# A hybrid encoder layer on eight cores: pair 0's tokens turned by TensorE, odd key weights' high part on GpSimd, closing part reordered

## The chip, the cores and the metric

The kernel runs on all 8 cores of one Trainium2 chip, each with its own 512 of the 4096 tokens; the cores do not talk to each other. The metric is the device time of the slowest core in microseconds (us). The engines are TensorE (PE; PEld is its weight load), VectorE (DVE), ScalarE (ACT), GpSimd (POOL) and SyncE (SP, which here only issues transfers). In what follows the names of the profile are used.

## The reference

One layer of a gated-linear-attention and short-convolution block, then a final norm:

```python
n = rmsnorm(x, norm_w); z = n @ w_in
q, k, v, g_gla, a_low, cb, cc, cu, g_conv = split(z)
log_a = log_sigmoid(a_low @ w_alpha_up + b_alpha) / 16
# state S_t = diag(a_t) S_(t-1) + k_t v_t^T; o_t = q_t^T S_(end of t's chunk of 64)
y_gla = rmsnorm(o, gla_norm_w) * silu(g_gla)
y_conv = cb * causal_conv3(cc * cu) * silu(g_conv)
h = x + concat(y_gla, y_conv) @ w_out
gate = sigmoid(h @ w_ple_gate + b_ple_gate)
out = rmsnorm(h + gate * (p @ w_ple), final_norm_w)
```

## The kernel before

Every core needs the state at the start of its own tokens, so it works through the 3584 tokens ahead of them (zeros where there are none), in 14 pairs of 128-token tiles, from the nearest pair backwards. Pairs 0 to 13 are this prefix; two more pairs are the core's own tokens. Every product of full precision is three matmuls of rounded parts (`three`): high by high, high by low, low by high. So each operand is split: a copy rounded to fp32r is the high part, and a subtraction gives the low part. Names ending in H and L are these parts.

For a prefix pair c the work is:

- `keys(c, t)`: TensorE multiplies the turned tokens (`XTH`, `XTL`, features on the partitions) with the key weights `KAH`, `KAL` (eight tiles k of 128 x 272), 24 matmuls for each of two token tiles t. `keys(c, t, (0,))` is its first half.
- ScalarE takes the squares of the plain tokens for the norm (`x_square`, `x_norm`), reads the keys out (`keys_out`: `k_sb` and `a_rep`), and TensorE turns a_rep (`turn_a`); ScalarE and VectorE split the result `aT` (`a_high`, `a_low`); `logits(c)` multiplies it with the small weight `wup`.
- VectorE cuts the logits (`logit_parts`), ScalarE does the log sigmoid, VectorE sums along the tokens (`scans`, with a state that goes from pair to pair), ScalarE takes the exponential (`decay`, tile `decT`), TensorE turns it (`turn_decay`), VectorE multiplies it into the keys (`decayed_keys`) and splits them (`split_keys`).
- `outer(p, t, fs)`: TensorE adds the outer product of decayed keys and the plain tokens (`XH`, `XL`, from `x_raw`) to M, two banks for each f; 6 matmuls of 512 columns for each f.

So each pair is loaded twice from HBM, once plain (`x_pre`, tile `x_raw`) and once turned by the host (`xt_pre`, tile `xt_raw`), 1 MiB each. After the prefix come M times the value weights, the core's own keys, values and states, the convolution, the output projection, and the gate. In the gate, feature tiles m = 0 to 4 run whole (512 tokens); tiles 5, 6, 7 run in two token halves (288 and 224 columns), so that the first half's final norm and stores lie beside the second half's products.

Every engine runs a list written out by hand, with semaphores between them; an instruction that waits holds up everything behind it on its engine. What touches the change:

- SP's list (lines 389 to 430) issues the loads in order: `vec`, four pieces of turned pair 0, two halves of turned pair 1, `ident`, `up_raw`, two halves of plain pair 0, turned pair 2, plain pair 1, then in turn. Turned pair 3 waits for pair 0's keys. The four pieces of the key weights `ka_raw` are issued from ScalarE's queue (line 1033).
- ScalarE's opening (from line 1034): for each of eight tiles k the copy of `KAH`, with a piece of `XTH` before every second one; then the copy of `wup`, which waits for `up_raw`; then both halves of pair 1's `XTH` (`second_high`); then squares, norm and read-out of pair 0.
- VectorE's opening (from line 1440): `first_split` (low parts of pair 0's `XTL`) and `KAL`; then pair 1's low parts, and so on. From pair 2 on VectorE makes the first half of XTH and ScalarE the second.
- TensorE's opening (from line 742): 20 products of constants into an unused bank (line 740), then `first_keys`, which waits tile by tile, then the keys, turns, logits and outer products of pairs 0 to 2 in a written order; from pair 3 on a loop.
- GpSimd has nothing to do from 2 us until it makes low parts of weights, from about 100 us.
- Closing part: `gate_sigmoid`, `square_out`, `final_scale` and `out_root` on ScalarE (from line 1180), `mix`, `sum_squares` and `scale_out` on VectorE, `out_mean` on TensorE (line 727 the sum, line 733 the last two tiles). Sigmoid needs one function table of ScalarE; Ln and Exp need another (LOG_EXP).

## Time and profile before

| | us |
|---|---|
| the runs shown | 492.5, 494.61, 509.7 |
| their median | 494.61 |
| the profiled execution, its own time | 494.53 |
| its span, slowest core (core 7) | 492.6 |
| spans of cores 0 to 7 | 491.2, 488.6, 490.9, 487.6, 489.7, 487.5, 487.6, 492.6 |

In the profiled execution's slowest core TensorE is busy 96% of the span (matmuls are pipelined, so this is not its peak), ScalarE 53%, VectorE 52%, GpSimd 30%. In the page's 40 slices TensorE is busy nine tenths or more but in the first, second, fourth and last, and the mean granted clock of the core is 0.983. The transfer engines are busy 30 to 90% of the time in the slices up to 160 us, and less afterwards. A row of a timeline gives the start in us, the duration in us, engine, line, operation, output tile <- input tiles, shape, and in brackets the idle time before it with what ended it. A row of a group gives the line, engine, operation, tiles and shapes, the count, busy us and mean ns of one, and idle us.

### The profile page before, as it was taken

How to read it: one execution, taken by the hardware profiler on the slowest of the kernel's cores; microseconds unless marked ns; L12 is line 12 of the kernel's file. 1: busy time of each engine (PE TensorE's matmuls, PEld its weight loads, DVE VectorE, ACT ScalarE, POOL GpSimd, SP SyncE). 2: the span in 40 equal slices, each digit the busy share in tenths (PEclk: the TensorE clock that was granted, in tenths of full speed). 3: DMA queues.
4: the chain of work that ended last, by engine and by line, in shares of the span. 5: the costliest groups of instructions: out<-in, count | busy, mean ns of one | idle time of the engine just before them, and what ended most of it. 6: DMA issues, size and time to landing. Idle time of an engine off the chain costs nothing.

```text
span 492.6 us, 7159 instructions; the slowest of 8 cores (487.5 to 492.6 us)
## 1 busy us (share of the span) xinstructions
PE 473.1 (96%) x2806; PEld 417.8 (85%) x2806; DVE 256.6 (52%) x375; ACT 263.5 (53%) x463; POOL 146.1 (30%) x81
## 2 busy tenths in 40 slices
PE   8597999999999999999999999999999999999994
PEld 8495888999999998788898798989898888888894
DVE  3467798898999986634405204054613111105645
ACT  3558688887777764756103322382742232455365
POOL 1000000002111111894000333528394577733300
PEclk9788999999999999999999999999999999999998
DMA  7977366765564206210001227422222332333004
GB/s 215 302 276 252 112 239 248 258 214 213 215 214 171 86 1 249 97 44 2 1 1 44 85 86 221 164 87 86 85 87 85 100 115 86 85 107 107 2 0 172
DMA packets 15714, 64.24 MB, mean 130 GB/s; under 512 B 1632, under 2 KB 3904, under 8 KB 11712
## 3 DMA queue, kind: packets, MB, share of 16 engines
q1 hardware_dynamic: 15104, 62.65, 37.6%
q10 hardware_dynamic: 576, 1.11, 0.8%
q8 instruction: 23, 0.38, 0.3%
q14 instruction: 11, 0.09, 0.1%
HBM read 61.67 MB, written 2.10 MB: 129 GB/s over the span
## 4 chain that ended last, share of the span: by engine, by line
PE 75%; DVE 10%; ACT 6%; DMA 4%; issue 3%; SPq 2%; POOL 1%; DVEq 0%; ACTq 0%
PE bank L504 23%; PE bank L505 23%; PE bank L506 23%; DMA x_raw<-x_pre_dram 3%; DVE sig L1230 3%; DVE res L1230 1%; DVE XL L1230 1%; DVE XTL L1230 1%; ACT sig L1186 1%; PE bank L572 1%; ACT out_sq L1194 1%; DVE cum L1310 1%; DMA w_raw<-w_tiles_dram 1%; ACT WH L852 1%; PE bank L552 1%
## 5 line engine op out<-in xcount | busy, mean ns | idle before, releaser
L447 POOL TENSOR_TENSOR WL<-w_raw,WH 128x1024 fp32r<-128x1024 f32 x40 | 98.5, 2471 | 224.7 <-ACT WH L852 224.6
L504 PE MATMUL bank<-NH,WH 128*128 128x512 f32 (+2 forms) x240 | 80.7, 336 | 1.1 <-POOL NL L447 1.1
L505 PE MATMUL bank<-NL,WH 128*128 128x512 f32 (+2 forms) x240 | 80.3, 334 | 0.0
L506 PE MATMUL bank<-NH,WL 128*128 128x512 f32 (+2 forms) x240 | 80.1, 334 | 0.0
L504 PE MATMUL bank<-KAH,XTH 128*128 128x272 f32 x224 | 67.3, 301 | 7.0 <-DVE XTL L1230 4.2
L506 PE MATMUL bank<-KAH,XTL 128*128 128x272 f32 x224 | 66.5, 297 | 0.0
L505 PE MATMUL bank<-KAL,XTH 128*128 128x272 f32 x224 | 66.5, 297 | 0.0
L852 ACT ACTIVATE WH<-w_raw 128x1024 fp32r<-128x1024 f32 x40 | 41.8, 1057 | 30.7 <-DMA w_raw<-w_tiles_dram 30.6
L504 PEld LDWEIGHTS bank<-KAH,XTH 128*128 128x128 f32 x224 | 44.1, 197 | 8.6 <-DVE XTL L1230 4.4
L504 PEld LDWEIGHTS bank<-NH,WH 128*128 128x128 f32 x240 | 45.2, 188 | 6.6 <-POOL NL L447 1.3
L506 PEld LDWEIGHTS bank<-NH,WL 128*128 128x128 f32 x240 | 45.2, 188 | 4.9
L505 PEld LDWEIGHTS bank<-NL,WH 128*128 128x128 f32 x240 | 45.3, 189 | 4.7
L504 PE MATMUL bank<-XH,KDH 128*128 128x512 f32 x112 | 47.0, 420 | 0.9 <-DVE XL L1230 0.9
L505 PE MATMUL bank<-XL,KDH 128*128 128x512 f32 x112 | 44.7, 399 | 0.0
L505 PEld LDWEIGHTS bank<-KAL,XTH 128*128 128x128 f32 x224 | 44.2, 197 | 0.4
L506 PE MATMUL bank<-XH,KDL 128*128 128x512 f32 x112 | 44.5, 398 | 0.0
L506 PEld LDWEIGHTS bank<-KAH,XTL 128*128 128x128 f32 x224 | 44.0, 197 | 0.0
L1230 DVE TENSOR_TENSOR XTL<-xt_raw,XTH 128x1024 fp32r<-128x1024 f32 (+1 forms) x30 | 34.2, 1142 | 12.9 <-ACT XTH L852 12.7
L1230 DVE TENSOR_TENSOR XL<-x_raw,XH 128x1024 fp32r<-128x1024 f32 x28 | 38.4, 1377 | 0.1
L447 POOL TENSOR_TENSOR NL<-xo,NH 128x514 fp32r<-128x514 f32 x8 | 11.8, 1480 | 75.4 <-ACT NH L852 75.4
L865 ACT ACTIVATE squares<-x_raw 128x1024 bf16<-128x1024 f32 x28 | 29.5, 1053 | 0.5
L504 PE MATMUL bank<-HH,WH 128*128 128x512 f32 (+2 forms) x88 | 29.6, 336 | 0.0
(172 smaller groups left out, 967.9 us busy)
## 6 DMA issues: line engine op xcount, KB each, us to landing
w_raw<-w_tiles_dram SPq DMA_DIRECT2D x40, 512.0 KB, 3.5
x_raw<-x_pre_dram SPq DMA_DIRECT2D x13, 1024.0 KB, 5.0
xt_raw<-xt_pre_dram SPq DMA_DIRECT2D x12, 1024.0 KB, 5.4
xo<-x_own_dram SPq DMA_DIRECT2D x2, 1028.0 KB, 8.5
own_tok<-x_tok_dram SPq DMA_DIRECT2D x2, 1024.0 KB, 8.6
wv_raw<-w_v_dram SPq DMA_DIRECT2D x1, 2048.0 KB, 11.6
res<-x_own_dram SPq DMA_DIRECT2D x1, 2048.0 KB, 12.4
ka_raw<-w_ka_dram ACTq DMA_DIRECT2D x4, 272.0 KB, 7.1
```

What stands on the lines that cost most here:

```text
L447: pool.tensor_tensor(out_ap, raw_ap, hi_ap.bitcast(F32), ALU.subtract).then_inc(done, 1)
L504: nc.tensor.matmul(out_ap, hi, rhs_hi, start=start, stop=False)
L505: nc.tensor.matmul(out_ap, hi, rhs_lo, start=False, stop=False)
L506: return nc.tensor.matmul(out_ap, lo, rhs_hi, start=False, stop=stop)
L552: mm = nc.tensor.transpose(bank[0:UP, t * P:t * P + P], a_rep[:, t], ident[:])
L572: mm = nc.tensor.transpose(bank[:, at:at + P], decT[:, f, t * P:t * P + P], ident[:])
L852: return nc.scalar.activation(out_ap, in_ap, ACT.Copy, **kw)
L865: nc.scalar.activation(squares[:], x_raw[p % 4][:, t], ACT.Square, accum_out=ssq[:, t:t + 1]).then_inc(x_sq, 1)
L1186: last_read(nc.scalar.activation(sig[m % 2][:, cols], bank[:, 0:cols.stop - cols.start], ACT.Sigmoid, bias=vec[:, V_BG + m:V_BG + m + 1]), ...
L1194: nc.scalar.activation(out_sq[m % 2][:, cols], res[:, m, cols], ACT.Square).then_inc(h2_sq, 1)
L1230: return nc.vector.tensor_tensor(out_ap, a, b, op)
L1310: nc.vector.tensor_tensor_scan(here[:, f, 1:PAIR + 1], z_min[:, f], loga[:, f], start, ALU.add, ALU.subtract).then_inc(scanned, 1)
```

## The change

- **Loads.** Pair 0's turned tokens are not loaded any more. The plain tokens of pair 0 come in four pieces (`x_raw_first`, the host has arranged the pieces one after another), each followed by a piece of the key weights, all on SP's queue, with `ident` ahead of them. Pair 1's turned halves, `up_raw`, turned pair 2 and plain pair 1 follow in that order.
- **Turning.** TensorE turns each piece with four transposes (`turn_first(i)`) into banks 0 to 3; ScalarE makes XTH from the bank (`first_high`), VectorE the low part from the bank (`first_split`). The first keys go piece by piece (`first_keys(i)`), each behind the next piece's turn. `x_square`, `x_high`, `x_low` and `outer` of pair 0 read the pieces' layout.
- **Key weights.** GpSimd makes KAH of the odd tiles k, ScalarE that of the even ones. VectorE makes KAL of both tiles of a piece and then the piece's low part.
- **Pair 1's high part** moves from ScalarE to VectorE (`xt_high(1, half)`); the copy of `wup` goes behind pair 0's read-out. ScalarE's half of pair 2's high part (`xt_high(2)`) is new; VectorE made both halves.
- **Order.** The hand-written order of pairs 0 to 2 changes on TensorE, ScalarE and VectorE; outer(0) comes later and in one piece.
- **Closing part.** ScalarE loads LOG_EXP and makes the first half's root directly after the sigmoid of tile 5's second half; that tile's square and scale come after the sigmoid of tile 6. VectorE squares the second halves of tiles 6 and 7 (`last_square`). ScalarE makes the second root before the last two scales. TensorE's idle products in the closing part go from 8 to 4 and stand ahead of tile 7's sum alone.

The diff, cut to its core (... where lines are left out; the changed bank numbers, semaphores, layouts of pair 0 in `x_square`, `x_high`, `x_low` and the host's arranging are as told above):

```diff
@@ -387,17 +390,16 @@
             sp.dma_start(vec[:], vectors).then_inc(vec_loaded, 16)
+            sp.dma_start(ident[:], eye).then_inc(eye_loaded, 16)
+            first_tokens = x_pre[0].rearrange("p t c -> p (t c)").rearrange("p (i t c) -> p i t c", i=4, t=2)
             for i in range(4):
                 k = slice(2 * i, 2 * i + 2)
-                sp.dma_start(xt_raw[0][:, k], xt_pre[0, :, k]).then_inc(xt_first[i], 16)
+                sp.dma_start(x_raw_first[:, i], first_tokens[:, i]).then_inc(x_first[i], 16)
+                sp.dma_start(ka_raw[:, k], w_ka[:, k]).then_inc(ka_first[i], 16)
             for half in range(2):
                 k = slice(4 * half, 4 * half + 4)
                 sp.dma_start(xt_raw[1][:, k], xt_pre[1, :, k]).then_inc(xt_second[half], 16)
-            sp.dma_start(ident[:], eye).then_inc(eye_loaded, 16)
             sp.dma_start(up_raw[:], w_up).then_inc(up_loaded, 16)
-            for t in range(2):
-                sp.dma_start(x_raw[0][:, t], x_pre[0, :, t]).then_inc(x_first[t], 16)
             load_xt(2)
             load_x(1)
...
+            pool.wait_ge(vec_loaded, 16)
+            for k in range(1, KT, 2):
+                pool.wait_ge(ka_first[k // 2], 16)
+                pool.tensor_scalar(KAH[:, k], ka_raw[:, k], vec[:, V_NORM + k:V_NORM + k + 1], None, ALU.mult).then_inc(
+                    ka_hi_odd, 1)
...
+            def turn_first(i):
+                name = f"xT{i}"
+                bank = fill(name)
+                pe.wait_ge(x_first[i], 16)
+                for k in range(2):
+                    for t in range(2):
+                        at = k * PAIR + t * P
+                        mm = nc.tensor.transpose(bank[:, at:at + P], x_raw_first[:, i, t, k * P:k * P + P], ident[:])
+                done(mm, name)
+            def first_keys(i):
+                wait_read(pe, f"xT{i}")
+                for k in range(2 * i, 2 * i + 2):
                     pe.wait_ge(ka_lo, k + 1)
-                    pe.wait_ge(first_lo, k // 2 + 1)
...
-                    if (m, half) == (KT - 2, 1):
+                    if (m, half) == (KT - 1, 1):
                         pe.wait_ge(out_rstd, 1)
                         idle(ps[USES["fstat0"][0]], END_IDLE)
...
             pe.wait_ge(memsets, 2)
-            idle(ps[3], WARM_UP)
+            idle(ps[7], WARM_UP)
             pe.wait_ge(memsets, 3)
-            idle(ps[3], FIRST_IDLE)
-            pe.wait_ge(first_hi, 1)
-            idle(ps[3], SHORT_IDLE)
-            first_keys()
-            keys(1, 0)
-            keys(1, 1, (0,))
+            pe.wait_ge(eye_loaded, 16)
+            turn_first(0)
+            idle(ps[7], SHORT_IDLE)
+            for i in range(4):
+                if i < 3:
+                    turn_first(i + 1)
+                first_keys(i)
+            keys(1, 0, (0,))
             turn_a(0)
-            keys(1, 1, (1,))
+            keys(1, 0, (1,))
             logits(0)
+            keys(1, 1)
             keys(2, 0)
-            keys(2, 1)
             turn_decay(0)
+            keys(2, 1, (0,))
             turn_a(1)
-            outer(0, 0, (0,))
+            keys(2, 1, (1,))
             logits(1)
-            outer(0, 1, (0,))
-            keys(3, 0)
+            outer(0, 0, (0, 1))
+            outer(0, 1, (0, 1)).then_inc(m_used, 1)
+            turn_decay(1)
+            keys(3, 0, (0,))
             turn_a(2)
-            turn_decay(1)
-            outer(0, 0, (1,))
+            keys(3, 0, (1,))
             logits(2)
-            outer(0, 1, (1,)).then_inc(m_used, 1)
             keys(3, 1)
-            outer(1, 0, (0, 1))
+            outer(1, 0, (0,))
             turn_decay(2)
             for p in range(FIRST_FULL, NPRE):
-                if p > FIRST_FULL:
-                    outer(p - LAG, 0, (0,))
-                else:
-                    outer(p - LAG, 1, (0,))
+                outer(p - LAG, 0, (0,) if p > FIRST_FULL else (1,))
                 turn_a(p)
                 if p > FIRST_FULL:
                     outer(p - LAG, 0, (1,))
-                    outer(p - LAG, 1, (0,))
-                    logits(p)
-                    outer(p - LAG, 1, (1,)).then_inc(m_used, 1)
-                else:
-                    outer(p - LAG, 1, (1,)).then_inc(m_used, 1)
-                    logits(p)
+                outer(p - LAG, 1, (0,))
+                logits(p)
+                outer(p - LAG, 1, (1,)).then_inc(m_used, 1)
...
             def first_high(i):
-                act.wait_ge(xt_first[i], 16)
+                bank = wait_filled(act, f"xT{i}")
                 k = slice(2 * i, 2 * i + 2)
-                copy(XTH[0][:, k], xt_raw[0][:, k]).then_inc(first_hi, 1)
-            def second_high(half):
-                act.wait_ge(xt_second[half], 16)
...
             def xt_high(p):
+                if p == 2:
+                    act.wait_ge(xt_lo, 2)
...
-            for i in range(4):
-                k = slice(2 * i, 2 * i + 2)
-                act.dma_start(ka_raw[:, k], w_ka[:, k]).then_inc(ka_first[i], 16)
...
-            for k in range(KT):
-                if k % 2 == 0:
-                    first_high(k // 2)
-                act.wait_ge(ka_first[k // 2], 16)
+            for i in range(4):
+                k = 2 * i
+                act.wait_ge(ka_first[i], 16)
...
-            act.wait_ge(up_loaded, 16)
-            copy(wup[:], up_raw[:]).then_inc(up_hi, 1)
-            second_high(0)
-            second_high(1)
+                first_high(i)
...
+            act.wait_ge(up_loaded, 16)
+            copy(wup[:], up_raw[:]).then_inc(up_hi, 1)
...
+            xt_high(2)
...
             for m, half, cols, name in gate_steps():
                 gate_sigmoid(m, half, cols, name)
-                if (m, half) == (KT - 2, 1):
-                    continue
-                if (m, half) == (KT - 1, 1):
-                    nc.scalar.preload_act_table_set(LOG_EXP)
-                    square_out(KT - 2, half, cols)
-                square_out(m, half, cols)
-                if (m, half) == (KT - 1, 1):
-                    final_scale(KT - 2, half, cols)
-                final_scale(m, half, cols)
-                if W_GATE + 5 + m < N_W:
-                    w_high(W_GATE + 5 + m)
                 if (m, half) == (WHOLE_GATES, 1):
                     nc.scalar.preload_act_table_set(LOG_EXP)
                     out_root(0)
-            out_root(1)
+                elif (m, half) == (WHOLE_GATES + 1, 1):
+                    square_out(WHOLE_GATES, half, cols)
+                    final_scale(WHOLE_GATES, half, cols)
+                elif (m, half) == (KT - 1, 1):
+                    nc.scalar.preload_act_table_set(LOG_EXP)
+                    out_root(1)
+                    final_scale(KT - 2, half, cols)
+                    final_scale(KT - 1, half, cols)
+                else:
+                    square_out(m, half, cols)
+                    final_scale(m, half, cols)
+                if W_GATE + 5 + m < N_W:
+                    w_high(W_GATE + 5 + m)
...
-                tt(XTL[0][:, k], xt_raw[0][:, k], XTH[0][:, k].bitcast(F32), ALU.subtract).then_inc(first_lo, 1)
+                bank = ps[USES[f"xT{i}"][0]]
+                last_read(tt(XTL[0][:, k], bank[:].rearrange("p (k c) -> p k c", k=2), XTH[0][:, k].bitcast(F32),
+                             ALU.subtract), f"xT{i}")
...
             for k in range(KT):
                 if k % 2 == 0:
-                    first_split(k // 2)
-                dve.wait_ge(ka_hi, k + 1)
+                    dve.wait_ge(ka_hi, k // 2 + 1)
+                else:
+                    dve.wait_ge(ka_hi_odd, k // 2 + 1)
...
-            xt_low(1, 0)
-            xt_low(1, 1)
+                if k % 2 == 1:
+                    first_split(k // 2)
+            for half in range(2):
+                xt_high(1, half)
+                xt_low(1, half)
...
+            a_low(0)
             xt_high(2, 0)
             xt_low(2, 0)
-            a_low(0)
-            xt_high(2, 1)
+            logit_parts(0)
             xt_low(2, 1)
-            logit_parts(0)
+            scans(0)
             make_halo_diag()
             x_low(0, 0)
-            scans(0)
-            xt_high(3, 0)
             decayed_keys(0)
             split_keys(0)
             a_low(1)
             x_low(0, 1)
             logit_parts(1)
+            xt_high(3, 0)
             xt_low(3, 0)
             scans(1)
             xt_low(3, 1)
+            decayed_keys(1)
+            split_keys(1)
             a_low(2)
             xt_high(4, 0)
-            decayed_keys(1)
-            split_keys(1)
             logit_parts(2)
             x_low(1, 0)
+            scans(2)
             xt_low(4, 0)
-            scans(2)
             xt_low(4, 1)
             x_low(1, 1)
...
+            def last_square(m, cols):
+                dve.wait_ge(h2_made, step_count(m, 1))
+                dve.wait_ge(acc_made, sum_count(min(m - 2, KT - 3), 1))
+                tt(out_sq[m % 2][:, cols], res[:, m, cols], res[:, m, cols], ALU.mult).then_inc(h2_sq, 1)
...
             for m, half, cols, name in gate_steps():
                 mix(m, half, cols, name)
-                if m < KT - 2:
-                    sum_squares(m, half, cols)
                 if (m, half) == (WHOLE_GATES, 1):
                     scale_out(0, 0)
                     scale_out(0, 1)
+                elif (m, half) == (WHOLE_GATES + 1, 1):
+                    sum_squares(WHOLE_GATES, half, cols)
+                    last_square(m, cols)
+                elif (m, half) == (KT - 1, 1):
+                    last_square(m, cols)
+                elif m < KT - 2:
+                    sum_squares(m, half, cols)
```

## Rows read from the trace of the kernel before

**Rows 1.** The page, its first line.

```profile
span 492.6 us, 7159 instructions; the slowest of 8 cores (487.5 to 492.6 us)
```

**Rows 2.** TensorE's waits, 0 to 70 us: total us, times, longest us.

```profile
PE bank L504 <- DVE XTL L1230: 4.2, 3, 3.0
PE bank L504 <- DVE KAL L1233: 2.7, 1, 2.7
PE bank L552 <- ACT a_rep L852: 2.1, 2, 1.9
```

**Rows 3.** Stretches: length, busy us and (instructions) of PE PEld DVE ACT POOL, clock, DMA, GB/s.

```profile
15.00:20.00 5.00, 4.58 (x24) 4.58 (x24) 2.30 (x5) 1.52 (x4) 0.00 (x0) 0.66 0.98 312
20.00:25.00 5.00, 1.99 (x10) 1.78 (x10) 2.78 (x3) 4.29 (x6) 0.00 (x0) 0.74 0.96 338
25.00:30.00 5.00, 5.00 (x26) 5.00 (x26) 1.92 (x2) 2.16 (x9) 0.00 (x0) 0.58 0.94 320
30.00:35.00 5.00, 5.00 (x42) 5.00 (x41) 3.53 (x5) 2.28 (x3) 0.00 (x0) 1.00 0.48 172
...
40.00:45.00 5.00, 3.70 (x12) 2.75 (x13) 3.45 (x6) 4.41 (x11) 0.00 (x0) 0.78 0.97 308
```

**Rows 4.** Timeline, 15 to 24 us: the last first piece, and pair 1's keys.

```profile
15.24 0.63 ACT L852 ACTIVATE XTH<-xt_raw 128x512 fp32r<-128x512 f32 x1 [0.18 <-DMA xt_raw<-xt_pre_dram]
...
16.52 0.91 DVE L1233 SCALAR_TENSOR_TENSOR KAL<-ka_raw,vec,KAH 128x272 fp32r<-128x272 f32 x2
...
23.24 0.60 PE L504 MATMUL bank<-KAH,XTH 128*128 128x272 f32 x1 [3.01 <-DVE XTL L1230]
```

**Rows 5.** One tile's transfers: plain pair 0's two halves; turned pair 2 (min/median/max).

```profile
L400 SPq DMA_DIRECT2D x_raw<-x_pre_dram x2: 709/1290/1872, 8.4 to 10.3; - x2
...
DMA to landing us min/median/max: 13.9/14.2/14.5
...
L361 SPq DMA_DIRECT2D xt_raw<-xt_pre_dram x1: 735/735/735, 11.0 to 11.0; - x1
...
DMA to landing us min/median/max: 15.8/15.8/15.8
```

**Rows 6.** GpSimd's groups; VectorE's gate products, 440 to 470 us (ns min/median/max).

```profile
L447 POOL TENSOR_TENSOR NL<-xo,NH 128x514 fp32r<-128x514 f32 x8 | 11.8, 1480 | 75.4 <-ACT NH L852 75.4
...
L444 POOL CAST MEAN_V<-mean_v 128x128 fp32r<-128x128 f32 x1 | 0.3, 290 | 0.0
...
L1230 DVE TENSOR_TENSOR sig<-sig,ple_sb x5: 691/2407/2427, 443.9 to 467.0; 128x512 f32<-128x512 f32 x5
```

**Rows 7.** VectorE's groups by form, 20 to 52 us.

```profile
L1230 DVE TENSOR_TENSOR XTL<-xt_raw,XTH 128x1024 fp32r<-128x1024 f32 x6 | 7.2, 1220 | 4.6 <-ACT XTH L852 4.5
...
L1247 DVE CAST XTH<-xt_raw 128x1024 fp32r<-128x1024 f32 x3 | 2.1, 686 | 2.1 <-DMA xt_raw<-xt_pre_dram 2.0
```

**Rows 8.** VectorE alone, one stretch: length, busy us (instructions), clock, DMA share, GB/s.

```profile
26.80:60.20 33.40, 25.19 (x39) 0.91 0.58 196
```

**Rows 9.** ScalarE's timeline, 37 to 42 us: decay(0), pair 1's square, last read-out.

```profile
37.87 0.64 ACT L965 ACTIVATE decT<-cum 128x512 f32<-128x512 f32 x1 [0.30 <-DVE cum L1310]
38.41 1.04 ACT L865 ACTIVATE squares<-x_raw 128x1024 bf16<-128x1024 f32 x1
...
41.22 0.31 ACT L852 ACTIVATE a_rep<-bank,rstd 128x48 f32<-128x48 f32 x1
```

**Rows 10.** TensorE's timeline, 60 to 65 us: turn_a(3).

```profile
64.06 0.38 PE L552 MATMUL bank<-ident,a_rep 128*96 128x128 f32 x2
```

**Rows 11.** Timeline of the end, 474 to 492.7 us.

```profile
482.57 0.55 PE L727 MATMUL bank<-acc,mean_d 128*128 128x224 f32 x2
...
483.37 0.39 DVE L1230 TENSOR_TENSOR sig<-sig,ple_sb 128x224 f32<-128x224 f32 x1
...
485.43 1.02 PE L733 MATMUL bank<-out_sq,mean_d 128*128 128x224 f32 x4 [0.53 <-ACT out_sq L1194]
...
487.40 2.16 DVE L1230 TENSOR_TENSOR res<-res,r_out 128x448 f32<-128x448 f32 x3 [1.51 <-ACT r_out L1206]
```

More of the change, by code:

```diff
@@ L67 @@
 WHOLE_GATES = 5
[L69 to L72 removed]
+WARM_UP, SHORT_IDLE = 20, 4
+END_IDLE = 4
 def whole(m):
@@ L102, in psum_uses @@
             order += [("q0", 4), ("q1", 5)]
-        order += [(f"k{c}{t}", 4 + t) for t in range(2) if c not in (1, 2)] + [(f"aT{c}", 6), (f"z{c}", 6)]
+        order += [(f"k{c}{t}", 4 + t) for t in range(2) if c != 1] + [(f"aT{c}", 6), (f"z{c}", 6)]
         if c == STAT_PERIOD:
```

56 lines of the change are left out of this document (34 added, 22 removed).

## The prediction

> **What bounds the kernel now.** The page comes first: the slowest core spans 492.6 us, the quickest 487.5 [rows 1]. The profiled execution took 494.53 us, so 1.9 us lie around the span; the median of the runs shown is 494.61, the same for this purpose. TensorE is busy 96% of the span, so an edit can only take away its idle time, its time at the lower clock, or the end. Next I read TensorE's waits in the first 70 us: 4.2 us on the low parts XTL, 2.7 on the low key weights KAL, 2.1 on a_rep [rows 2]. Then the stretches: the granted clock averages 0.66 from 15 to 20 us and 0.58 from 25 to 30, against 1.00 from 30 to 35; between the two levels (1.2 and 2.4 GHz) 26 matmuls fit into 5 us instead of 42, so a low stretch of 5 us loses 16 x 0.12 = 1.9 us of work. From 40 to 45 it is low again, after the wait on a_rep [rows 3]. The three waits (9.0 us) and three low spells (1.9 each) waste some 15 us of the slowest core's opening, and that is where this change works; from 64 us on nearly no wait is left, so what is gained before it should reach the end.
>
> What sets the opening is the order of landing. The last first-pair piece is taken up at 15.24, its KAL is done at 16.52 + 0.91 = 17.4, and pair 1's keys wait until 23.24 for their XTL, since ScalarE first waits for up_raw, queued behind pair 1 [rows 4]. Plain pair 0 lands at 10.3 + 13.9 = 24.2, and only then pair 2's turned tokens, at 11.0 + 15.8 = 26.8 [rows 5].
>
> **The transfers.** The change drops the turned copy of pair 0 (1 MiB) and loads the plain copy in its place. What must land before pair 0's keys is the same 2.2 MB plus the small ident, so I keep 15.2 us for it. Pair 1 is not moved. Pair 2 moves into the place where plain pair 0 landed: the bytes ahead of it are the same, so 24.2 in place of 26.8. Each later piece moves up by one place too. The price of a gain here is 2.6 us, read off [rows 5].
>
> **First keys.** TensorE adds 16 transposes; they lie in its waits for the pieces. ScalarE loses four KAH copies and TensorE now waits for its copy out of the bank rather than for a transfer. After the last landing the same four steps follow as before (KAH, high part, KAL, low part), so pair 0's operands are ready at 17.4 as now, and its last 12 matmuls end near 19.2. GpSimd makes the odd KAH. No row shows this operation: the nearest below is its 128x128 cast, 0.29 us, the nearest above its two-input subtraction of 128x514, 1.48 us. By columns the latter gives 1.48 x 272/514 = 0.78, which I take, as it multiplies by a scalar and is more than a cast [rows 6]. It starts at the same landing as ScalarE's KAH of the even tile, and on VectorE the even tile's KAL, 0.91/2 = 0.46 us [rows 4], goes first, so it costs nothing; at 1.48 it would cost some 0.5. VectorE takes over both high parts of pair 1: two casts of 0.69 and two low parts of 1.22, 3.8 us [rows 7], so it is free near 17.4 + 3.8 = 21.2, but for the small low parts of wup and of pair 0's aT. Pair 2 lands at 24.2: some 2 us of cover for all of these edits. Pair 1's first half is ready at 17.4 + 0.69 + 1.22 = 19.3, so its keys follow pair 0's with no wait, instead of at 23.24 [rows 4].
>
> There is a row against the GpSimd edit. VectorE's 128x512 product in the gate stage takes 2.41 us in the median and 0.69 at its shortest; the long ones stand beside a running GpSimd subtraction [rows 6]. The Trainium skill (SBUF — State Buffer, section SBUF: two separate sides) says that the two share a port pair as an exclusive lock, also when a VectorE operation has two SBUF inputs and the GpSimd operation reads SBUF. By that rule each KAL can be held by the KAH beside it, some 0.5 us on the last tile; without the rule it is nothing. Inside those 2 us of cover both give the same sum; in a core whose pair 2 lands early the rule costs 0.5.
>
> **From pair 2 to the loop.** Now VectorE's queue is behind the landing. From its high part of pair 2 to the scans of pair 2 it was busy 25.2 us in the window 26.8 to 60.2 [rows 8]. That window holds three things that the new order puts elsewhere: a low part of pair 4, behind the scans (1.2); the second high part of pair 2, on ScalarE (0.7); and the small low part of aT, ahead of the landing (estimated 0.4). So the list is 22.9 us long, and from 24.2 it ends at 47.1 if VectorE never waits. It will wait: logit_parts(0) now stands behind pair 2's first half, which delays decay(0) to about 30.8 (24.2 + 0.69 + 1.22, about 4 for the logit parts, the other low part and the scans, and 0.64 for the exponential [rows 9]), then ScalarE's square, norm and two read-outs (38.41 to 41.53, 3.1 us [rows 9]) put a_rep of pair 1 at 33.9, its turned copy and aT near 34.5, where VectorE has waited 1.1; and by the same reckoning the turned decay of pair 1 comes 0.3 and logits(2) 0.4 late. With about a tenth at each of the nine other hand-overs I take 2.7 in all, so the scans end at 49.8. Then come decay(2), 0.64, and again square, norm and two read-outs, 3.1 us [rows 9]: a_rep of pair 3 at 53.5. Nothing on TensorE is later: from 19.3 its 144 key matmuls (18.0 us at 0.125), 36 outer products of 512 columns (8.5 at 0.235, scaled by width) and an estimated 2.5 of small ones end at 48.3. So turn_a(3) comes at 53.5.
>
> Before, turn_a(3) ran at 64.06 [rows 10], with six outer products of pair 1 done that the new order puts after it: 6 x 0.235 = 1.4. Like for like that is 62.6, so the opening gains 62.6 - 53.5 = 9.1 us on the slowest core. A quick core, 5.1 us ahead now, has its plain pair 0 earlier too and meets TensorE's own 48.3; it gains less, near 7, and stays ahead. The slowest core decides.
>
> **Low clock.** The new order still has waits: about 1.7 us before the last first keys, and 0.6 to 1.1 each near 28, 31, 33, 50 and 53 us. The old low spells came after waits of 1.9 to 3.0 us [rows 2, 3]. A low spell at 17 to 21 us is covered by the landing of pair 2; one near 35, where TensorE has work without end, costs 1.9. I count half of that, 1.0.
>
> **The end.** ScalarE goes to LOG_EXP directly after the sigmoid of (5,1) and back 1.8 us sooner, so the last sigmoid no longer waits for a table: it can start when the product ends, near 482.55, not after 482.89 as the second of a pair. VectorE then does mix(7,1), 2 x 0.39, behind two operations for tiles 5 and 6, and squares in place of ScalarE, 0.39 more: 484.4. TensorE has one pair of sums left in place of two, half of 1.02, after its four idle products: 485.1. Log and root keep their 0.95 (486.45 to 487.40), so the last scalings start at 486.0 in place of 487.40: 1.4 us [rows 11]. The two final scalings moved behind the root (0.9) lie beside the first of VectorE's three scalings, which last 2.16 in all; without that cover the gain is 0.5. The shorter idle run costs nothing while the clock stays up.
>
> **Sum.** 494.5 - 9.1 - 1.4 + 1.0 = 485.0 us.
>
> **The rivals.** (1) The forecast with its own bounds, 483 to 487: the landing differs by a microsecond, no low spell or a full one. 0.47. (2) Better, 480 to 483: the worst core is luckier in its transfers. In its quickest core the opening already ends 5.1 us earlier [rows 1]; if pair 2 lands by 22.5 everywhere and VectorE never waits, turn_a(3) comes at 22.5 + 22.9 + 3.7 = 49.1 and the time is near 480. For it: nothing in the program differs between cores. Against: the worst of eight counts. 0.22. (3) Worse, 487 to 491: VectorE waits more than 2.7 us because each link waits for another engine, and two low spells follow; 2 us of waits and two spells of 1.9 instead of 1.0 make 485.0 + 2 + 2.8 = 489.8. For it: chains of three engines, five waits close together. 0.21. (4) The first landing merely moves: the pieces of plain tokens wait for TensorE's transposes and ScalarE's queue, and pair 2 comes no earlier. Then only the end and the skipped wait on up_raw remain, 491 to 496. 0.06. (5) Slower: all loads of the opening now go through SP's queue, where the key weights, half of the first bytes, went through ScalarE's. If one queue moves only half as fast with pieces of 2 KB per partition, the first 2.2 MB land some 13 us later and the time passes 497; it decides against the change when that landing comes 10 us later. Against it: from 20 to 25 us SP's queue alone kept the transfer engines 96% busy at 338 GB/s [rows 3]. 0.04.
>
> **How the numbers follow.** The likeliest case gives 485.0. The range 480.5 to 490.5 leaves out the lowest part of (2), the top of (3), and (4) and (5), under 0.2. A difference of 2%, 9.9 us, is about what a measurement of this kernel can tell from no change, so the border lies at 484.7: faster holds (2) and somewhat under half of (1), 0.42; slower the far part of (5), 0.02; the same 0.56.
>
> **What would show it.** Right: pair 1's keys start by 20 us, XTH of pair 2 near 24, turn_a(3) near 53.5 on the slowest core with VectorE nearly without idle time before it, and one pair of L733 sums after the last square. Wrong: KAL beside GpSimd taking over 1 us with pair 2 landed early; the wait of the first keys growing; or low clock beyond one 5 us stretch after 25 us.

## The result, and the profile after

The changed kernel took 485.52, 487.39 and 487.82 us, the kernel before beside it 492.01 to 494.61; the ratio is 0.988, 95% interval [0.985, 0.990]. Measured once more with more rounds it was 0.987 [0.984, 0.989], with times of 484.9 to 487.6 us. So the change is worth 1.2 to 1.4%, about 6 us, less than 2%. (Executions in which a whole die ran at a lower granted clock are left out on both sides, here and below.) The prediction said 485.0, range 480.5 to 490.5.

The first lines of the page of the changed kernel, from its execution of 487.82 us, then its spans and clocks by core, answer to [rows 1]. PEclk is TensorE's granted clock and DMA the busy share of the transfer engines, both in tenths, in 40 equal slices of the span.

```profile
span 486.0 us, 7178 instructions; the slowest of 8 cores (481.1 to 486.0 us)
...
PEclk9999999999999999999999999999999999999998
DMA  6987457745554208110001227322222332223005
```

```profile
core 0: 486.0 us, clock 0.996
core 1: 481.4 us, clock 0.996
core 2: 482.9 us, clock 0.993
core 3: 484.7 us, clock 0.995
core 4: 482.1 us, clock 0.996
core 5: 481.2 us, clock 0.996
core 6: 482.1 us, clock 0.998
core 7: 481.1 us, clock 0.997
```

The slowest core is now core 0, and it stands alone: six cores end 3 to 5 us ahead of it. In the other two executions of this measurement the slowest was core 5 (483.7) and core 6 (485.6), in the second measurement core 6 or 4. The mean over the cores fell from 489.5 to 482.7. The reader should keep the mean and the slowest core apart, since the slowest core alone is the time.

TensorE's waits in core 0, 0 to 70 us (total us, times, longest us), answer to [rows 2]:

```profile
PE bank L511 <- DVE XTL L1247: 4.0, 3, 1.7
PE bank L544 <- DMA x_raw_first<-x_pre_dram: 2.8, 3, 1.7
PE bank L588 <- ACT decT L986: 1.5, 3, 0.8
PE bank L568 <- ACT a_rep L870: 1.2, 4, 0.5
```

The wait on KAL is gone, and the longest single wait is 1.7 us where it was 3.0. What is left is for transfers, directly (L544) or through VectorE (L511). Next the way to `turn_a(3)`, from core 0's timeline: ScalarE's last first KAH, VectorE's XTH of pairs 1 and 2, and TensorE's turn of pair 3's a_rep in two halves. The rows answer to [rows 4, 5, 10].

```profile
18.89 0.52 ACT L870 ACTIVATE KAH<-ka_raw,vec 128x272 fp32r<-128x272 f32 x1 [2.45 <-DMA ka_raw<-w_ka_dram]
...
22.11 0.69 DVE L1264 CAST XTH<-xt_raw 128x1024 fp32r<-128x1024 f32 x1 [1.06 <-DMA xt_raw<-xt_pre_dram]
...
27.68 0.69 DVE L1264 CAST XTH<-xt_raw 128x1024 fp32r<-128x1024 f32 x1 [0.63 <-DMA xt_raw<-xt_pre_dram]
...
57.30 0.29 PE L568 MATMUL bank<-ident,a_rep 128*96 128x128 f32 x1 [0.47 <-ACT a_rep L870]
57.77 0.32 PE L568 MATMUL bank<-ident,a_rep 128*96 128x128 f32 x1 [0.18 <-ACT a_rep L870]
```

The last key weights landed at 18.9 us, and pair 2's tokens at 27.7; in the slowest core before, core 7, the last first piece was taken up at 15.2 [rows 4], and pair 2 landed at 26.8 [rows 5]. So in the slowest core neither came earlier than before, and its gain lies behind the landing: from pair 2's start to `turn_a(3)` it was 62.6 - 26.8 = 35.8 us before, like for like, and is 57.6 - 27.7 = 29.9 now (57.6 stands for the two halves as if they came together). VectorE's idle time in it was 33.40 - 25.19 = 8.2 us up to the end of pair 2's scans [rows 8]; now, from 27.68 to 53.96, it is 3.3, of which six waits make 2.7 (0.24, 0.16, 1.26, 0.42, 0.33, 0.30) and small gaps the rest. The second half of `turn_a(3)` follows pair 2's start by 30.1 us, and that distance is 30.06 to 30.13 us in all eight cores: one chain, started at different times. Those starts are 22.2 to 25.3 us in the other seven, and in five of them VectorE takes pair 2 up without any wait for its transfer. There it is VectorE's own list of low parts that ends then, with a last wait of 0.2 to 0.8 us for pair 0's aT in it.

The end, from core 0's timeline, answers to [rows 11]:

```profile
477.38 0.45 ACT L1203 ACTIVATE sig<-bank,vec 128x224 f32<-128x224 f32 x1 [0.45 <-PE bank L513]
477.44 0.62 PE L748 MATMUL bank<-acc,mean_d 128*128 128x224 f32 x2
...
478.71 0.39 DVE L1247 TENSOR_TENSOR out_sq<-res 128x224 f32<-128x224 f32 x1
...
479.16 0.64 PE L754 MATMUL bank<-out_sq,mean_d 128*128 128x224 f32 x2
479.84 0.45 ACT L1221 ACTIVATE r_out<-bank,eps 128x224 f32<-128x224 f32 x1 [0.72 <-PE bank L754]
...
480.74 1.39 DVE L1247 TENSOR_TENSOR res<-res,r_out 128x448 f32<-128x448 f32 x2 [0.67 <-ACT r_out L1223]
```

From the start of the last sum to the first last scaling it is 480.74 - 477.44 = 3.30 us, before 4.83: 1.5 us gained. Like for like, `turn_a(3)` came at 57.6 against 62.6, so the opening gave 5.0 (5.9 from the chain, 0.9 lost at the landing). With the end's 1.5 that is 6.5 of the 6.6 us by which the span fell. In the mean over the eight cores the parts are others: pair 2 is taken up at 23.7 instead of 24.8, the way from there to `turn_a(3)` fell from 34.4 (like for like) to 29.9, and with the end's 1.5 this makes 7.2 us, beside 6.8 in the spans. No run undoes the new order behind pair 2 by itself; its share is read from these rows.

### The profile page after: what moved, and what is told of

Same layout as the page of the kernel before. It is cut to its first block, busy times and chain, and to the rows that moved or that the text cites. A ratio compares the mean times of both kernels' runs of the same rounds, so it can differ in the third digit from the quotient of the medians.

```text
span 486.0 us, 7178 instructions; the slowest of 8 cores (481.1 to 486.0 us)
## 1 busy us (share of the span) xinstructions
PE 467.8 (96%) x2814; PEld 412.5 (85%) x2814; DVE 258.6 (53%) x378; ACT 259.7 (53%) x456; POOL 150.2 (31%) x85
## 4 chain that ended last, share of the span: by engine, by line
PE 85%; DVE 4%; DMA 3%; SPq 3%; ACT 2%; issue 2%; POOL 1%; DVEq 0%; ACTq 0%
PE bank L511 26%; PE bank L512 26%; PE bank L513 26%; DMA xt_raw<-xt_pre_dram 3%; PE bank L588 1%; DVE XTL L1247 1%; SPq L401 1%; DVE cum L1332 1%; PE bank L711 1%; PE bank L568 1%; SPq L397 1%; PE bank L577 1%; DVE XL L1247 1%; SPq L402 1%; POOL NL L454 1%
## 5 line engine op out<-in xcount | busy, mean ns | idle before, releaser
L511 PE MATMUL bank<-NH,WH 128*128 128x512 f32 (+2 forms) x240 | 80.7, 336 | 1.1 <-POOL NL L454 1.1
L511 PE MATMUL bank<-KAH,XTH 128*128 128x272 f32 x224 | 65.4, 292 | 4.0 <-DVE XTL L1247 4.0
L513 PE MATMUL bank<-KAH,XTL 128*128 128x272 f32 x224 | 64.6, 288 | 0.0
L870 ACT ACTIVATE WH<-w_raw 128x1024 fp32r<-128x1024 f32 x40 | 41.8, 1056 | 29.6 <-DMA w_raw<-w_tiles_dram 29.5
L511 PEld LDWEIGHTS bank<-NH,WH 128*128 128x128 f32 x240 | 45.2, 188 | 6.5 <-POOL NL L454 1.3
L511 PEld LDWEIGHTS bank<-KAH,XTH 128*128 128x128 f32 x224 | 42.2, 189 | 5.2 <-DVE XTL L1247 3.1
L511 PE MATMUL bank<-XH,KDH 128*128 128x512 f32 x104 | 42.9, 412 | 0.0
L512 PEld LDWEIGHTS bank<-KAL,XTH 128*128 128x128 f32 x224 | 42.1, 188 | 0.4
L513 PEld LDWEIGHTS bank<-KAH,XTL 128*128 128x128 f32 x224 | 42.1, 188 | 0.0
L512 PE MATMUL bank<-XL,KDH 128*128 128x512 f32 x104 | 40.9, 394 | 0.0
L513 PE MATMUL bank<-XH,KDL 128*128 128x512 f32 x104 | 40.9, 393 | 0.0
L1247 DVE TENSOR_TENSOR XL<-x_raw,XH 128x1024 fp32r<-128x1024 f32 x26 | 36.0, 1390 | 0.1
L1247 DVE TENSOR_TENSOR XTL<-xt_raw,XTH 128x1024 fp32r<-128x1024 f32 x26 | 31.4, 1212 | 0.1
L511 PE MATMUL bank<-HH,WH 128*128 128x512 f32 (+2 forms) x88 | 29.6, 336 | 0.0
L513 PE MATMUL bank<-HH,WL 128*128 128x512 f32 (+2 forms) x88 | 29.4, 334 | 0.0
```

Source lines behind the costliest of these rows:

```text
L511: nc.tensor.matmul(out_ap, hi, rhs_hi, start=start, stop=False)
L512: nc.tensor.matmul(out_ap, hi, rhs_lo, start=False, stop=False)
L513: return nc.tensor.matmul(out_ap, lo, rhs_hi, start=False, stop=stop)
L870: return nc.scalar.activation(out_ap, in_ap, ACT.Copy, **kw)
L1247: return nc.vector.tensor_tensor(out_ap, a, b, op)
```

## The experiments

My theory was the prediction's: what lands first sets the start, then one chain through VectorE and ScalarE, and the end is a separate 1.4 us. The rivals: the single queue is slow; the chain's waits come from another place; GpSimd's part costs something.

**One queue or two.** The key weights go back to ScalarE's queue.

```diff
-                sp.dma_start(ka_raw[:, k], w_ka[:, k]).then_inc(ka_first[i], 16)
...
+            for i in range(4):
+                k = slice(2 * i, 2 * i + 2)
+                act.dma_start(ka_raw[:, k], w_ka[:, k]).then_inc(ka_first[i], 16)
```

> The four key weight pieces go back to ScalarE's queue, the rest stays as changed. Queue theory: one queue for all first pieces made them land late and unevenly in the slowest core; then ScalarE's last first-piece KAH starts by 16.3 us in all eight cores (before: 14.1 to 16.3; changed: 13.9 to 18.9), the slowest core's turn_a(3) comes near 54.5 in place of 57.8, and the time falls 2 to 3 us below the changed kernel's 487. Chance theory: landing in one core of eight is late by chance whichever queue issues it; then the spread of that start stays above 3 us and the time stays within 1.5 us of 487.

Measured 488.1 us, ratio 0.989 [0.987, 0.991]. The last first KAH started between 13.5 and 19.6 us over the cores, in the changed kernel between 13.9 and 18.9. Core 4 was late here, and its span the longest, 486.2. But that was not a landing: its last key weights were there by 14.6 us, where GpSimd takes them up. TensorE had waited 3.32 us for the first plain piece, until 11.4, then ran at the lower level, 1.2 GHz, most of the time (granted clock 0.50 from 14 to 17 us, 0.56 from 17 to 20), and ScalarE waited for its turns. So the last KAH's start does not tell the landing in this run, and whether one queue makes it late stays open; the time is no better with two.

**The closing part, undone and alone.** First the closing part of the kernel before in the changed kernel; then the new closing part in the kernel before (the same lines with the signs exchanged).

```diff
-                if (m, half) == (WHOLE_GATES, 1):
-                    nc.scalar.preload_act_table_set(LOG_EXP)
-                    out_root(0)
-                elif (m, half) == (WHOLE_GATES + 1, 1):
-                    square_out(WHOLE_GATES, half, cols)
-                    final_scale(WHOLE_GATES, half, cols)
...
+                if (m, half) == (WHOLE_GATES, 1):
+                    nc.scalar.preload_act_table_set(LOG_EXP)
+                    out_root(0)
+            out_root(1)
```

> The closing part as it was before, the opening as changed. My step: the new closing part is worth 1.4 us, so from the start of the last sum (L727 before, L748 now) to the first last scaling it is 4.8 us again in place of 3.3, and the time is about 1.5 us above the changed kernel. Rival: the stores after the last scaling set the end, so the time stays within 0.3 us. The opening is untouched: from VectorE's high part of pair 2 to turn_a(3) stays 30.1 us in each core, and the landing of the first keys is one more draw of the single queue.

> The kernel before with the new closing part alone. The prediction's 1.4 us for the end: from the start of the last sum to the first last scaling 3.3 to 3.5 us instead of 4.83, and 491.9 to 492.3 us beside 493.3 to 493.6 of the kernel before. Rival: the end is not on the path of the slowest core, because something else ends last; then no difference.

Undone: 487.3 us, 0.987 [0.985, 0.990], no difference to the changed kernel in the time. Yet in its slowest core the last sum starts at 474.84 and the last scaling at 479.65, 4.81 us, as before. Its opening was luckier: no core began pair 2 after 24.2 us. The time of the slowest core alone would have called the closing part worthless; the mean span of a core does show a part of it. Chips differ (489.1 to 490.0 us for the kernel before on three of them), so it is set beside the kernel before on the same chip: it is 6.0 us less here (489.6 to 483.6), 6.7 less in the repeat of the changed kernel (489.1 to 482.4). Alone, where the opening varies less, it shows: 0.997 [0.996, 0.998], and the slowest core's span is 490.5 in the mean of 11 executions against 491.9 of the 14 beside it, 1.4 us. The rows of core 4 of that run (last sum, last scaling) are 3.30 us apart:

```profile
482.00 0.62 PE L727 MATMUL bank<-acc,mean_d 128*128 128x224 f32 x2
...
485.30 2.16 DVE L1230 TENSOR_TENSOR res<-res,r_out 128x448 f32<-128x448 f32 x3 [0.67 <-ACT r_out L1206]
```

**GpSimd's part undone.** ScalarE makes all eight KAH.

```diff
-            pool.wait_ge(vec_loaded, 16)
-            for k in range(1, KT, 2):
-                pool.wait_ge(ka_first[k // 2], 16)
-                pool.tensor_scalar(KAH[:, k], ka_raw[:, k], vec[:, V_NORM + k:V_NORM + k + 1], None, ALU.mult).then_inc(
-                    ka_hi_odd, 1)
...
+                k += 1
+                copy(KAH[:, k], ka_raw[:, k], scale=vec[:, V_NORM + k:V_NORM + k + 1]).then_inc(ka_hi_odd, 1)
```

> All eight KAH on ScalarE again, GpSimd makes none; the rest as changed. If GpSimd held VectorE's port beside it, KAL of the even tile would be shorter here than in the changed kernel, where it takes 0.50 us. My step: GpSimd's copy is hidden; KAL stays 0.50 us, the step from the last KAH of ScalarE to VectorE's high part of pair 2 changes by less than 0.5 us, and the time stays within the spread of the landing, 1.5 us. Rival: GpSimd's 0.96 us is on the path, and the opening gets 0.5 us shorter.

Measured 485.9 us, 0.984 [0.982, 0.987]. Its four executions (485.0 to 487.1) lie among the seven of the changed kernel (484.9 to 487.8), and the mean span of a core is 482.5 here and 482.4 there. So GpSimd's part brings nothing that these runs show. Nor does it cost anything on this path: where neither waits for a transfer, from the start of ScalarE's KAH of the last piece to VectorE's high part of pair 2 it is 7.64 us here (core 2) and 7.65 in the changed kernel (cores 4 and 7). The groups by form, 0 to 25 us of core 0, show what VectorE's KAL takes beside GpSimd's KAH (changed kernel, first fence) and without (this run):

```profile
L1250 DVE SCALAR_TENSOR_TENSOR KAL<-ka_raw,vec,KAH 128x272 fp32r<-128x272 f32 x8 | 4.0, 502 | 11.6 <-ACT KAH L870 11.6
L444 POOL TENSOR_SCALAR KAH<-ka_raw,vec 128x272 fp32r<-128x272 f32 x4 | 3.9, 966 | 14.7 <-DMA ka_raw<-w_ka_dram 14.7
```

```profile
L1247 DVE SCALAR_TENSOR_TENSOR KAL<-ka_raw,vec,KAH 128x272 fp32r<-128x272 f32 x8 | 3.7, 499 | 9.9 <-ACT KAH L865 9.9
```

502 ns against 499. And they do run at the same time: in core 0 GpSimd's last KAH goes from 18.95 to 19.91, VectorE's KAL begins at 19.45.

**One MiB more ahead of pair 2.** A transfer into a tile that nothing reads is put before pair 2's (the tile and its semaphore are left out).

```diff
+            sp.dma_start(spare[:], xt_pre[0]).then_inc(spare_loaded, 16)
             load_xt(2)
```

> One transfer of 1 MiB that nothing uses is put between up_raw and turned pair 2, where plain pair 0 stood before; the rest as changed. Landing theory: turned pair 2 and all behind it land about 2.7 us later, VectorE's high part of pair 2 starts at that landing in every core (25 us or later, in place of 22.2 to 27.7), turn_a(3) follows 30.1 us later as before, and the time rises by 2 to 3 us. Rival: VectorE's own queue sets that start (in five of eight cores of the changed kernel it did), so the later landing is covered and the time rises by less than 1 us.

Measured 489.5 us, 0.992 [0.989, 0.995]. Now VectorE waits for pair 2's transfer in every core, 0.54 to 4.64 us, and takes it up at 25.5 in the mean instead of 23.7; the mean span of a core is only 4.5 us below that of the kernel before beside it (489.6 to 485.0), where the repeat of the changed kernel is 6.7 below. The distance to `turn_a(3)` stays 30.1. So the start of that chain goes through to the end. One MiB at 338 GB/s [rows 3] is 3.1 us of transfer, and 1.8 of it arrive at pair 2's start: by this estimate the cover ahead of it is some 1.3 us in the mean.

**Later loads held back.** SP issues pair 1's loads, and all behind them, only when the last first piece has landed.

```diff
+            sp.wait_ge(ka_first[3], 16)
             for half in range(2):
                 k = slice(4 * half, 4 * half + 4)
                 sp.dma_start(xt_raw[1][:, k], xt_pre[1, :, k]).then_inc(xt_second[half], 16)
```

> SP issues pair 1's loads, and all behind them, only after the last key weights have landed; nothing else is changed. Theory: the spread of the first landing over the cores (last KAH start 13.9 to 18.9 us in the changed kernel's profile) is competition for memory, part of it from cores that are already loading pair 1; then without those loads the latest core comes forward, to 16 us or less, and the spread shrinks from 5 us to under 2.5. Rival: each core's first landing is set by its own first 2.2 MB; then the spread stays at 3 to 5 us. Either way pair 1 is asked for some 2 us too late after an idle stretch of the transfer engines, so pair 2's high part moves from 22.2 to 27.7 us to about 23 to 28 and the time from 487.6 to 487 to 489.

The last KAH started between 13.6 and 15.2 us: the latest core came forward by 3.7 us and the spread fell from 5.0 to 1.5, as the theory said. The hold costs more behind it: pair 2 is taken up at 25.5 in the mean, 23.7 without the hold. Measured 488.9 us in the mean, ratio 0.990 [0.987, 0.993]. So transfers that are not needed yet do delay the first ones. The stretches of the changed kernel show at what rate each core loads (after length and ScalarE: clock, share of busy transfer engines, GB/s; each core's two rows are 8 to 11 and 11 to 14 us; of the four pairs two are shown, cores 0 and 1, cores 6 and 7):

```profile
core 0: us, ACT busy (x), PEclk, DMA share, GB/s
8.00:11.00 3.00, 1.01 (x2) 1.00 1.03 229
11.00:14.00 3.00, 1.01 (x2) 1.00 0.94 182
...
core 1: us, ACT busy (x), PEclk, DMA share, GB/s
8.00:11.00 3.00, 2.11 (x4) 1.00 0.98 256
11.00:14.00 3.00, 0.93 (x2) 1.00 0.97 212
...
core 6: us, ACT busy (x), PEclk, DMA share, GB/s
8.00:11.00 3.00, 2.01 (x4) 1.00 0.93 197
11.00:14.00 3.00, 1.06 (x3) 1.00 1.05 404
...
core 7: us, ACT busy (x), PEclk, DMA share, GB/s
8.00:11.00 3.00, 1.09 (x3) 1.00 1.00 363
11.00:14.00 3.00, 1.45 (x3) 1.00 1.03 298
```

All these transfer engines are busy, 93 to 105%, and yet a core gets 182 or 404 GB/s. Sum them by neighbours, from 8 to 11 us: cores 0 and 1 have 485, 2 and 3 564 (368 + 196), 4 and 5 562 (385 + 177), 6 and 7 560 (197 + 363). Three pairs have the same sum, shared two to one. The Trainium skill (HBM Reference, section Specifications (TRN2)) says that the two cores of a domain share its bandwidth, and gives 716 GB/s for it; the sums here fit the sharing, but reach 485 to 564 in this stretch and 626 to 704 from 17 to 20 us. From 11 to 14 us the pair of cores 0 and 1 falls to 394, while the others have 564 to 702: that is the pair with the latest core. But core 1 of the same pair had its last key weights at 15.2 us.

The bytes that a core has moved (its rate times the time, in these traces) show the other part. The first loads hold 2.25 MB. With the hold every core has moved 2.2 to 2.3 MB when its last KAH starts. In the changed kernel it is 2.9 to 3.5 MB in the five cores in which ScalarE waits for that piece, so 0.7 to 1.3 MB of the core's own later loads had moved before its last first piece was there. Core 0 had moved 2.25 MB by 15.0 us, the others by 12.0 to 12.5. By this estimate the low rate makes some 3 us of core 0's lateness, and in the 3.9 us from 15.0 to 18.9 it moved 1.1 MB more than the first loads hold.

**The changed kernel again.** Nothing is edited.

> The changed kernel once more, unedited, for the spread of its first landing and of its time, beside the two kernels that hold pair 1's loads. If the late landing of one core in the first profile (last KAH start 18.9 us against 13.9 to 17.3 in the others) is a matter of which core is unlucky in an execution, another core is the latest here, by 1 to 3 us, and the time is again 485.5 to 488; if it belongs to core 0, core 0 is the latest again.

The latest cores were 6 and 7 (18.1 and 18.2 us), not core 0, and from 11 to 14 us this pair had 389 GB/s, the other three 606 to 691. So which core is late changes from execution to execution. In both profiles the latest core is in the pair whose common rate falls, but the fall is not what makes every late landing: core 6 had moved 2.25 MB by 12.0 us, as early as most, and 4.1 MB when its last KAH started at 18.1. Why the rate falls, and why the later loads come through first, is open.

**The squares earlier.** Between the exponential and a_rep ScalarE takes a square, in pair 1 and again in pair 3; both are moved ahead, into time in which ScalarE idles (pair 1's lines are shown). Plain pair 1 comes in two halves so that the first square need not wait for both.

```diff
+            for t in range(2):
+                sp.dma_start(x_raw[1][:, t], x_pre[1, :, t]).then_inc(x_second[t], 16)
-            load_x(1)
...
+            x_square(1, 0)
...
+            x_square(1, 1)
```

> ScalarE takes pair 1's and pair 3's squares earlier, in its own idle time, instead of between the exponential and a_rep; plain pair 1 is loaded in two halves so that the first square need not wait for both. Theory: VectorE's 2.7 us of waits between pair 2's high part and the scans, and the 3.7 us after them, come from the chain exponential, square, norm, read-out, a_rep; then the way from pair 2's high part to the second half of turn_a(3) falls from 30.1 to about 28.7 to 29.0 us in every core and the time by about 1.2 us, to some 486.3. Rival: VectorE's own list is what fills the 30.1 us (its waits are taken up by other late tiles); then the way stays above 29.8 and the time at 487.5.

In seven of eight cores the distance from pair 2 to the first half of `turn_a(3)` fell from 29.6 to 28.1, in one to 28.75. In core 7 VectorE's wait before the low part of aT of pair 1 shows why (changed kernel first, then this run):

```profile
32.92 0.42 DVE L1247 TENSOR_TENSOR aT<-bank,aT 32x256 fp32r<-32x256 f32 x1 [1.21 <-ACT aT L870]
```

```profile
32.30 0.42 DVE L1251 TENSOR_TENSOR aT<-bank,aT 32x256 fp32r<-32x256 f32 x1 [0.33 <-ACT aT L872]
...
50.70 0.38 PE L570 MATMUL bank<-ident,a_rep 128*96 128x128 f32 x2
...
51.51 0.47 PE L513 MATMUL bank<-XH,KDH 128*128 128x512 f32 x1 [0.42 <-DVE XL L1251]
...
53.65 0.50 PE L579 MATMUL bank<-aT,wup 96*128 96x256 f32 x2 [0.50 <-DVE aT L1251]
...
61.44 0.60 PE L590 MATMUL bank<-ident,decT 128*128 128x128 f32 x4
```

So the chain is what the prediction had named. The time is 0.985 [0.983, 0.988], not told apart from the changed kernel's 0.987 and 0.988; a core's mean span is 8.0 us below the kernel before beside it (490.0 to 482.1), against 6.7 in the repeat. Not all of the gain goes through. Counted from pair 2, pair 3's `turn_decay` in core 7 comes after 38.8 us (61.44 - 22.63) instead of 39.7 (62.05 - 22.33), so of 1.5 us gained 0.9 are left. The last rows show where the rest went: behind `turn_a(3)` TensorE now waits 0.42 us for VectorE's XL and 0.50 for its low part of aT, where in the changed kernel it waits for nothing up to `turn_decay`. VectorE is the next bound there, not TensorE's own work.

**Squares earlier, and all KAH on ScalarE.**

> The edit with the earlier squares, and all eight KAH on ScalarE as in the kernel before. If GpSimd's part is worth nothing, as the prediction has it, this run equals the one with the earlier squares alone within 0.5 us; if VectorE is held by GpSimd's KAH or GpSimd's 0.97 us is late for the last tile, it is 0.5 us or more faster; if ScalarE's eight copies hold the first high parts, it is slower by 0.4 to 0.8 us.

0.983 [0.980, 0.985], four executions of 484.9 to 485.7. All four are quicker than the three with GpSimd's KAH (486.0 to 487.2), by 1.4 us in the mean, and by the border in the expectation, 0.5 us, that would be a cost of GpSimd's part. But a core's mean span is 481.8 against 482.1, and from the last KAH to pair 2 it is 7.5 us here (core 0) against 7.7 there (cores 5 and 7). So the larger part of the 1.4 looks like landings; that isn't shown. The seven executions of the changed kernel took 484.9 to 487.8.

**Short holds, on top of that.** As the hold above, but for the third and for the second of the four pieces.

```diff
+            sp.wait_ge(ka_first[2], 16)
```

```diff
+            sp.wait_ge(ka_first[1], 16)
```

> Earlier squares and all KAH on ScalarE, as in the run of 485.5 us, and pair 1's loads are issued only when the third of the four pieces of the key weights has landed. Theory: cores compete for memory, so a short hold, which leaves no gap in the core's own transfers (the last two pieces, 0.53 MB, are still to come), brings the latest core's last KAH to 16 us or less and its pair 2 to 25 us or less; time 483.5 to 485. Rival: the hold costs as much as it brings, since pair 1 and pair 2 land later in every core (XTH of pair 2 past 24 us in the mean); time 485.5 to 487.

> As the hold at the third piece, but at the second. Theory: the competition is met by half, no gap at all, time between the run without a hold (485.5) and the hold at the third piece. Rival: as without a hold, 485.5, spread of the last KAH 2.5 us or more.

The third piece: last KAH (the first of the last piece's two) 13.1 to 15.4 us, but pair 2 at 24.1 in the mean and 26.7 at the latest; 485.3 to 486.3 us, 0.986 [0.984, 0.988], as the rival had it. The second: last KAH 13.2 to 14.8, pair 2 at 22.6 in the mean, 23.8 at the latest, 0.983 [0.981, 0.984], 483.8 to 484.6 us in five executions. This is the best version tried: a mean of 484.2 us against 485.9 of the changed kernel (484.9 to 487.6, none as quick as the slowest here) and 492.7 of the kernel before, on the same chip. Whether the hold itself brings anything isn't shown: without it the ratio, from another chip, was the same 0.983. Only the spread of the last KAH's start is shown to shrink: the latest core starts it at 14.8 to 15.4 us in the three profiles with a hold, and at 16.2 to 18.9 in the seven without one in which SP's queue alone loads.

## Why the prediction was near, and which steps missed

**The transfers: the step that failed.** "I keep 15.2 us" for the first pieces, and pair 2 at 24.2. Same bytes, so same time; but the rate isn't the same in each core and execution, and a core's own later loads moved 0.7 to 1.3 MB before its last first piece was there. In the slowest core the pieces landed at 18.9 and pair 2 at 27.7. Of the 9.1 us that the prediction gave the opening, 2.6 were this landing; it lost 0.9 instead. That is 3.5 us of the missing 4.1 (9.1 - 5.0), and the bound that I gave it, "a microsecond", was too narrow. The rows of before came from one core of one execution, whose first landing was in the middle of its eight (the last piece of XTH was taken up at 13.9 to 16.2 us). That the transfer engines were busy, [rows 3], said nothing on the rate that a core gets. In the quick cores, on the other hand, pair 2 did come at 22.2 to 22.8, earlier than forecast. In the mean over the cores `turn_a(3)` came at 53.5, the time forecast for the slowest one.

**VectorE free at 21.2, with 2 us of cover.** Missed too. Counted from the last KAH the list took 7.6 us in core 7 (14.68 to 22.33), where I had 6.0 from 15.2, without the two small low parts (0.41 and 0.42). With pair 2 landing at 22 there was no cover: five cores wait on VectorE, not on the transfer.

**The chain from pair 2 to `turn_a(3)`:** 29.3 predicted, 29.9 measured, the other 0.6 of the 4.1. VectorE's list was 23.0 us long where 22.9 were counted, but its idle time 3.3 where 2.7 in all were allowed; the 1.1 for a_rep of pair 1 measured 1.26. The squares moved ahead took such a wait from 1.21 to 0.33, so its cause is shown.

**Low clock:** 1.0 us was counted, core 0 lost nothing; [rows 3] had 0.66, 0.74, 0.58 and 0.78. Other cores did fall. Core 2 had 0.64 from 11 to 14 us and 0.79 from 14 to 17, amid the first keys; its last KAH, at 16.4, waited for no transfer. In core 3, 17 to 20 and 20 to 23 us, TensorE was busy for 0.50 us and then at the lower level for most of a stretch (clock 0.58):

```profile
17.00:20.00 3.00, 0.50 (x2) 0.50 (x3) 2.16 (x4) 2.68 (x5) 1.65 (x5) 0.85 1.02 327
20.00:23.00 3.00, 3.00 (x17) 3.00 (x16) 2.93 (x4) 2.15 (x9) 0.00 (x0) 0.58 0.88 278
```

Ahead of the fall it had waited 2.57 us in one piece, for XTL (until 19.50 us). In core 0 TensorE was idle for 3.2 us from 17 to 26 us, in pieces of 1.7 us at most, and the clock stayed at 1.00.

**First keys on GpSimd:** 0.78 us estimated, 0.97 measured, inside its bounds (0.29 and 1.48). That it would cost nothing agrees with the 7.64 and 7.65 us above. The lock rule that the prediction quotes from the Trainium skill (SBUF — State Buffer, section SBUF: two separate sides), by which it would have cost 0.5, did not show: KAL takes 0.50 us either way.

**The end:** 1.4 predicted, 1.5 in the rows, 1.4 alone on the chip. Moved by 5.13 us (482.57 - 477.44), the last sigmoid starts at 482.51 (predicted 482.55), the last square is done at 484.23 (484.4), the last scaling starts at 485.87 (486.0).

With the measured terms the sum is 494.5 - 5.0 - 1.5 = 488.0, and the profiled execution took 487.82. The forecast was 3.0 below that because 4.1 too much for the opening and 1.0 too much for the clock partly cancelled. Other executions, at 484.9 to 486.0 us, are near it; no trace shows how their transfers landed. The first three lie around the border of the rivals (1) and (3), 487, but not by (3)'s mechanism: VectorE's idle time was 0.6 us over the forecast, not 2, and core 0 had no low spell. Rival (2), 480 to 483, needed more than a good landing: core 4 took pair 2 up at 22.2, but with VectorE's idle time as long there `turn_a(3)` came at 52.1, not 49.1, and its span is 482.1, a time near 484. Rival (5), one queue as the limit, is refuted by the result: the last KAH started at 13.9 to 18.9 us, not 10 us later than before, and the run with two queues is no faster. Rival (4), a landing that merely moves, was right on core 0's transfers (27.7 against 26.8), though not on the reason, as ScalarE waited 2.45 us for the key weights' transfer itself; and its price of 491 to 496 left out the 5.9 us that the new order takes out of the chain behind them. The prediction held 2% to be about what a measurement of this kernel can tell from no change; the intervals here reach a quarter of a per cent to either side, and 1.2% is clear of no change.

## What to carry to other kernels

When a time is set by the slowest of eight cores and the work before it is a transfer, read the landing in all cores and in more than one execution: a gain of 1.5 us at the end was invisible here beside the luck of one landing. Test a small edit where that luck is small, as the closing part alone on the kernel before. And once a chain is shortened, look which hand-over binds next: of 1.5 us off the chain 0.9 were left, since TensorE then waited for VectorE twice.

## What the runs showed that I had not expected

Neighbouring cores share a rate: while one gets 363 to 385 GB/s the other gets 177 to 197, and a moment later it is the other way round, with all their transfer engines shown busy. In two profiles one pair fell to some 390 GB/s in sum from 11 to 14 us, and the latest core was in that pair. Loads issued early, behind the urgent ones in the same queue, do not stay behind: 0.7 to 1.3 MB of them had moved when a core's last first piece came, in one case 1.9 MB (4.1 - 2.25), and holding them back brought the latest first landing from 18.9 to 15.2 us. Whether they also delay the neighbour's first pieces wasn't told apart.
